# Expert weights of the down projection requested one expert later, and a last expert without the gather that follows it

**Profiler page.** The page is one execution under the profiler, slowest core; times in us unless marked ns, Lnnn a source line. Parts: engine busy times, 40 slices in busy tenths (PEclk is TensorE's granted clock), DMA queues, the critical chain, the costliest instruction groups (busy, mean ns, idle before and its releaser), DMA issues.

```text
span 1304.7 us, 18542 instructions
## 1 busy us (share of the span) xinstructions
PE 1192.7 (91%) x7533; PEld 616.2 (47%) x7533; DVE 484.2 (37%) x744; ACT 248.9 (19%) x350; POOL 5.6 (0%) x10
## 2 busy tenths in 40 slices
PE   6996999999799999999999989899999989899996
PEld 6986998998543333333333333333333333333332
DVE  6846866655422223222222222222222222222224
ACT  5427644534400001000010010000010010000011
POOL 0000100000000000000000000000000000000000
PEclk9998999999989999999999999999999999999998
DMA  8523564552979999999999999999999999999991
GB/s 316 190 97 154 208 206 154 192 186 104 398 327 414 428 430 427 427 430 428 427 429 429 427 429 429 427 429 428 428 428 430 428 428 429 428 428 428 429 427 54
DMA packets 36526, 461.26 MB, mean 354 GB/s; under 512 B 4224, under 2 KB 4240, under 8 KB 5392
## 3 DMA queue, kind: packets, MB, share of 16 engines
q1 hardware_dynamic: 36000, 459.82, 84.7%
q0 software_dynamic: 208, 0.54, 0.2%
q10 hardware_dynamic: 288, 0.46, 0.1%
HBM read 459.76 MB, written 1.05 MB: 353 GB/s over the span
## 4 chain that ended last, share of the span: by engine, by line
DMA 52%; PE 43%; DVE 2%; ACT 1%; issue 1%; SPq 0%; ACTq 0%; DVEq 0%
DMA late<-in_w_gate_up 51%; PE ps L1225 17%; PE ps L1100 5%; PE ps L1101 5%; PE ps L1102 5%; PE ps L1119 2%; PE ps L1121 2%; PE ps L1120 2%; PE ps L1135 1%; PE ps L1276 1%; PE ps L1250 1%; DMA raw<-in_dense 1%; ACT whi L420 1%; PE ps L1284 1%; PE ps L1185 1%
## 5 line engine op out<-in xcount | busy, mean ns | idle before, releaser
L1225 PE MATMUL ps<-late,s 128*64 128x512 f32 x1128 | 515.4, 600 | 65.8 <-DMA late<-in_w_gate_up 64.9
L1226 PE MATMUL ps<-late,s 128*64 128x512 f32 x1128 | 515.4, 600 | 0.0
L1225 PEld LDWEIGHTS ps<-late,s 128*64 128x64 f32 x1128 | 143.6, 137 | 392.3 <-issue 255.1
L987 DVE TENSOR_TENSOR res<-res,ps 128x1024 f32<-128x1024 f32 x66 | 80.6, 1221 | 267.7 <-PE ps L1276 267.7
L1100 PE MATMUL ps<-act_hi,whi 128*128 128x256 f32 x576 | 163.6, 284 | 1.5 <-DVE act_lo L661 1.5
L1101 PE MATMUL ps<-act_lo,whi 128*128 128x256 f32 x576 | 163.0, 283 | 0.0
L1102 PE MATMUL ps<-act_hi,wlo 128*128 128x256 f32 x576 | 163.0, 283 | 0.0
L577 ACT ACTIVATE s<-ps 128x512 f32<-128x512 f32 x64 | 34.7, 594 | 571.7 <-PE ps L1226 571.7
L1226 PEld LDWEIGHTS ps<-late,s 128*64 128x64 f32 x1128 | 143.6, 137 | 0.0
L680 DVE TENSOR_TENSOR wlo<-raw,whi 128x2048 fp32r<-128x2048 f32 x48 | 110.0, 2294 | 73.6 <-ACT whi L420 73.4
L1226 PE MATMUL ps<-raw,s 128*64 128x512 f32 x272 | 123.9, 598 | 0.0
(11 more groups left out here) (175 smaller groups left out, 985.9 us busy)
## 6 DMA issues: line engine op xcount, KB each, us to landing
late<-in_w_gate_up SPq DMA_DIRECT2D x125, 2048.0 KB, 25.5
raw<-in_w_down SPq DMA_DIRECT2D x32, 2048.0 KB, 25.6
raw<-in_dense SPq DMA_DIRECT2D x51, 1024.0 KB, 4.8
late<-in_w_down SPq DMA_DIRECT2D x16, 2048.0 KB, 25.3
s<-in_w_down SPq DMA_DIRECT2D x16, 2048.0 KB, 25.3
raw<-in_w_gate_up SPq DMA_DIRECT2D x2, 2048.0 KB, 10.8
s<-in_w_gate_up SPq DMA_DIRECT2D x1, 2048.0 KB, 13.5
res<-in_x SPq DMA_DIRECT2D x2, 512.0 KB, 5.3
```

The lines of the kernel that those rows point to most:

```text
L987: V.tensor_tensor(res[:, t, :], res[:, t, :], ps[:, OUT_BANK[t]:OUT_BANK[t] + 2, :].rearrange("p b n -> p (b n)"), ALU.add)\
L1225: nc.tensor.matmul(ps[0:SLOTS, bank, :], x_tile, lower, start=start, stop=stop)
L1226: return nc.tensor.matmul(ps[SLOTS:P, bank, :], x_tile, upper, start=start, stop=stop)
```

**Timings so far.**

| what | value |
|---|---|
| median of 3 runs | 1311.43 us (1308.37 to 1311.65) |
| the profiled execution's own time | 1306.64 us |
| its span | 1304.7 us |
| granted TensorE clock over the span | 0.988 |
| TensorE busy (PE) | 1192.7 us, 91% |
| VectorE and ScalarE busy | 484.2 us, 248.9 us |
| expert weight requests | 2048 KB each; gate and up 25.5 us from issue to landing |

**Computes.**

```python
logits = (xn @ w_router + b_router)
top_val, top_idx = lax.top_k(logits, 4)
gates = softmax(top_val)
# for each expert e, with the tokens that chose it (x_e) and their gates g_e
hgu = x_e @ w_gate_up[e] + b_gate_up[e]          # 1024 x 2048: 8.4 MB
g, u = minimum(hgu[:, :1024], 7), clip(hgu[:, 1024:], -7, 7)
hact = (u + 1) * (g * sigmoid(1.702 * g))
y_e = hact @ w_down[e] + b_down[e]               # 1024 x 1024: 4.2 MB
x[tokens of e] += g_e * y_e
out = rms_norm(x, norm_final)
```

**Patch.** Up to expert 15 SyncE asks as before: GU(e + 1), then D(e + 1). It then asks for GU(16), GU(17) and D(16), and from there on for GU(e + 1) and then D(e), to the last three: GU(31), D(30), D(31). The `used` waits of most of the later down requests are left out, since the waits of the gate and up requests ahead of them cover them. In TensorE's last pass the gather for expert 32, which does not exist, is gone, with a semaphore increment in its place; `turn` comes ahead of the down matmuls instead of between their halves; both `output` calls stand behind the wait for `up_biased`. On ScalarE the last sigmoid comes ahead of the last but one copy of the down result.

```diff
--- before.py
+++ after.py
@@ -132,6 +132,7 @@
 PAIRS = ("raw01", "raw23", "scores", "split0", "split1", "split2", "set0", "set1")
 FIRST = ("set0", "raw01", "scores", "raw23")
 LATE = ("split0", "split1", "split2", "set1")
+SHIFT = 7
 
 
 def first_slot(r, k):
@@ -335,15 +336,31 @@
                     for jj in range(DN_CHUNKS // 2):
                         used(r, 0, DN_CHUNKS + DN_CHUNKS * half + 2 * jj + 1)
                         load_down(r, 0, half, jj)
-                with sp.Fori(0, EXPERTS // 2 - 1) as i:
+
+                def next_gate_up(e):
+                    for kk in range(GU_CHUNKS // 2):
+                        used(r, e, 2 * kk + 1)
+                        load_gate_up(LATE[kk], e + 1, kk)
+
+                with sp.Fori(0, SHIFT) as i:
                     for half in range(2):
                         e = i * 2 + (1 + half)
-                        for kk in range(GU_CHUNKS // 2):
-                            used(r, e, 2 * kk + 1)
-                            load_gate_up(LATE[kk], e + 1, kk)
+                        next_gate_up(e)
                         for jj in range(DN_CHUNKS // 2):
                             used(r, e, GU_CHUNKS + 2 * jj + 1)
                             load_down(r, i + 1, half, jj)
+                next_gate_up(2 * SHIFT + 1)
+                next_gate_up(2 * SHIFT + 2)
+                for jj in range(DN_CHUNKS // 2):
+                    load_down(r, SHIFT + 1, 0, jj)
+                with sp.Fori(SHIFT + 1, EXPERTS // 2 - 1) as i:
+                    for half in range(2):
+                        next_gate_up(i * 2 + (1 + half))
+                        for jj in range(DN_CHUNKS // 2):
+                            load_down(r, i + half, 1 - half, jj)
+                for jj in range(DN_CHUNKS // 2):
+                    used(r, EXPERTS - 2, GU_CHUNKS + 2 * jj + 1)
+                    load_down(r, EXPERTS // 2 - 1, 1, jj)
                 with sp.If(r + 1 < n):
                     for kk in range(GU_CHUNKS // 2):
                         if 2 * kk < DN_CHUNKS:
@@ -595,8 +612,8 @@
                     rows_copied(r, e)
                     gate_sigmoid(r * EXPERTS + e)
                     rows_out(r, e, GU_CHUNKS)
+                gate_sigmoid((r + 1) * EXPERTS)
                 rows_copied(r, EXPERTS)
-                gate_sigmoid((r + 1) * EXPERTS)
                 rows_copied(r, EXPERTS + 1, DN_CHUNKS)
             act.preload_act_table(ACT.Sqrt)
 
@@ -1315,9 +1332,8 @@
                 pe.wait_ge(S["bd_added"], TT)
                 turn(r, 0)
 
-                def expert(r, i, half):
-
-                    e = i * 2 + (1 + half)
+                def gates(r, e):
+
                     input_ready(r, e)
                     for k in range(GU_CHUNKS):
                         if k == 2:
@@ -1328,6 +1344,11 @@
                             pe.wait_ge(S["up_biased"], r * EXPERTS + e)
                             output(r, e, 1)
                         gate_up(gate_slot(r, e, k), k)
+
+                def expert(r, i, half):
+
+                    e = i * 2 + (1 + half)
+                    gates(r, e)
                     select(r, e + 1)
                     pe.wait_ge(S["h_ready"], r * EXPERTS + e)
                     for j in range(DN_CHUNKS):
@@ -1340,11 +1361,17 @@
                     expert(r, i, 0)
                     expert(r, i, 1)
                 last_pair = EXPERTS // 2 - 1
-                expert(r, last_pair, 0)
+                gates(r, EXPERTS - 1)
+                pe.sem_inc(S["sel_done"], 1)
+                pe.wait_ge(S["added"], 2 * (r * BLOCKS + EXPERTS - 1) + 2)
+                turn(r, EXPERTS - 1)
+                pe.wait_ge(S["h_ready"], r * EXPERTS + EXPERTS - 1)
+                for j in range(DN_CHUNKS):
+                    down(r, last_pair, 0, j)
                 turn_weights(r, EXPERTS)
-                output(r, EXPERTS, 0)
                 pe.wait_ge(S["up_biased"], (r + 1) * EXPERTS)
-                output(r, EXPERTS, 1)
+                for t in range(TT):
+                    output(r, EXPERTS, t)
                 pe.wait_ge(S["h_ready"], (r + 1) * EXPERTS)
                 down(r, last_pair, 1, 0)
                 down(r, last_pair, 1, 1)
```

**Estimate beforehand.** The prediction took the weight stream at 428 GB/s as the limit, its end unmoved. Down of expert 30 9.8 us earlier plus a gap 2 us shorter made 11.8 us: 1311.4 - 11.8 = 1299.6 us, range 1296 to 1305 us.

**Outcome.** The kernel now needs 1.1% less time.

| | before | changed |
|---|---|---|
| median | 1310.73 us (1308.37 to 1311.65, 4 runs) | 1295.43 us (1294.26 to 1295.83, 4 runs) |
| ratio, 95% interval | | 0.9885 [0.9869, 0.9901] |
| profiled execution, its span | 1306.64 us, 1304.7 us | 1295.35 us, 1293.6 us |
| granted TensorE clock over the span | 0.988 | 0.987 |

The kernel is 15.3 us faster by the medians, and 11.3 us by the two profiled executions.

The account below looks back on a forecast made before the run.

Parts of the forecast that it names:

- The bytes stay the same and the stream stays full: Expert round: weights still move at 428 GB/s, 4.9 us per 2 MB request, and the stream ends at the same time.
- main risk: From the hand-over near expert 16, late down weights drain the queue; at 1 us per pass it ends at 1315 us.
- The down matmuls of expert 30 end 9.8 us earlier, at 1270.5 us: Tail: second-half down weights land at 1266.9 us, matmuls take about 3.6 us, ending at 1270.5 instead of 1280.3 us.
- D(31) did not bind either: Tail: the second half of expert 31's down weights lands at 1276.7 us and hardly binds.
- The gather and the turn lie in waiting time and add nothing: TensorE's last pass: gather of 1.5 us and turn of 1 us fall into waiting time, adding nothing to the 9.8 us.
- The gap between the down matmuls of experts 30 and 31 shrinks from 6 to 4 us: Between the last two downs: expert 31's activation finishes early, so the 6 us wait becomes an estimated 4: 2 us less.
- The time from which the sum was taken: Whole kernel: 1311.4 us was the starting time, from which 11.8 us was subtracted to give 1299.6 us.

**Why the forecast was right about the order of the requests and too small in its size.**

**The main cause.** The kernel became 15.3 us faster by the medians. Two traces, laid over each other by the landing of the weights, show 12.6 us of it (37.8 us from the landing at that place of the stream to the end before, 25.2 us now), and 9.7 of these come from the order of the last requests. The weight stream moves 427 to 430 GB/s in every slice from about 420 us on, and its end did not move. What moved is the work behind its end. Before, only the two down requests of expert 31 stood behind the gate and up weights of expert 31; now the four down requests of experts 30 and 31 do, and these gate and up weights are there two requests, 9.75 us, earlier. With this order alone, and nothing else of the change, the span fell from 1304.7 to 1293.5 us (9.7 us by the order, 1.5 us by a scatter that ran at the full clock) and the median by 9.8 us (ratio 0.9929 [0.9905, 0.9953]). With the edits of the last pass alone, on TensorE and ScalarE, the median fell by 3.4 us (ratio 0.9983 [0.9966, 1.0]).

**The bytes stay the same and the stream stays full: right.** The forecast named as its main risk that the queue would run dry at the hand-over near expert 16. It did not: no slice from the 14th to the 39th falls under 427 GB/s, and moving the hand-over to expert 27 gave a span of 1291.8 us. Asked for later, the down weights now wait longer in the queue: from issue to landing D(30)'s second half took 34.6 us, where such a request took 25.3 to 25.6 us before. The rate of 427 to 430 GB/s on one core is close to the 425 GB/s that the Trainium skill, page "DMA: Bandwidth & Descriptors", section "Measured (HBM→SBUF, 128 partitions, SWDGE, issued from GpSimd)", gives for 16 MB, with the other core of the pair idle.

**The down matmuls of expert 30 end 9.8 us earlier, at 1270.5 us: right.** They ended at 1272.0 us in the changed kernel's trace, whose last landings are 1.5 us later than in the trace before (D(30)'s second half at 1268.4 us, where 1266.9 us was forecast, after a first request for expert weights that came 2.4 us later). Against the landings that is 9.7 us less. With the new order alone, in an execution without that delay, their second half started at 1266.95 us and ended at 1270.6 us. D(31) did not bind either, as forecast: the chain of waits has no DMA after 1268.4 us.

**The gather and the turn lie in waiting time and add nothing: right.** With both still in place and the new order alone, the span was 1293.5 us; with the gather gone, the turn moved and the sigmoid in its old place it was 1293.6 us, from the same first request. The fit is close: with both in place the turn ended at 1266.93 us, 0.02 us before the weights were used.

**The gap between the down matmuls of experts 30 and 31 shrinks from 6 to 4 us: the step that was mis-sized.** It shrank from 6.0 to 3.2 us, 2.9 us where 2 were forecast. Two causes, each seen in traces, carry about half of it each. With ScalarE's last sigmoid put back behind the copy of the down result the gap was 4.5 us and the end 1.4 us later against the landings. The other 1.5 us had not been seen at all: in both traces of the kernel before, TensorE's granted clock fell to 0.50 (1.2 GHz) at the end of the wait ahead of the scatter or right after it, and stayed there through most of the scatter, and its eight matmuls took 3.5 us; in all the kernels with an edit it stayed at 1.00 and they took 1.99 us. The forecast quoted the 3.53 us and put it down to a gap within the scatter; there is none, as the clock of that stretch shows. The Trainium skill, page "TensorE: Matmul & The Clock Gate", section "What's actually happening", says that the clock is gated to 1.2 GHz after idleness and has only the two levels; the trace agrees that the fall follows a wait, of 2.15 us here, but with the new order alone, and with the sigmoid in its old place (2.20 us), a wait as long was followed by no fall. What makes the difference was not tried, so which part of the change, if any, keeps the clock up is not shown.

**The time from which the sum was taken: too high, and the larger part of the miss.** The forecast took 11.8 us off 1311.4 us, the median of three executions, and the four timed beside the changed kernel were about as slow (1310.7 us). All 40 timed executions of the kernel before have a median of 1309.1 us, which is 2.3 us of the 4.2 us by which the forecast was too high. The tail, 12.6 us instead of 11.8 us, is another 0.8 us. With both put right the sum is 1296.5 us, inside the range, and about 1 us more is not found in the traces.

**What stays open: 12.6 us by the traces, 15.3 and 14.5 us by the medians of two sets.** Executions of the kernel before range over 8 us (1305.5 to 1313.6 us). A second trace, of an execution of 1310.9 us, shows the same 38 us from the landing of GU(31) to the end and a delay ahead of the steady stream, with a granted clock of 0.983 over the span instead of 0.988. Of 36 executions of before whose clock is listed, 16 had a clock under 0.985; of eight of the changed kernel, in two sets, none had, though it asks and computes the same up to expert 15. Compared at 0.985 and more the difference is 12.4 us (medians 1307.6 and 1295.1 us). The fall in the tail lowers the mean clock of the kernel before by about 0.001 (an estimate: the 3.5 us of the scatter at half the clock, of 1305 us), so this is a rough sorting. With the new order alone, or with a later hand-over, two of four executions each did show the lower clock and took 1299 to 1300.5 us. Whether the changed kernel meets it more seldom for a reason, or by luck in eight executions, is not shown.

**What to carry to other kernels.**

Where a weight stream at full rate sets the time, look at the order of its last requests: put last those after which the least work is left, and add up, line by line, what follows the last landing. Moving requests past others cost nothing here, as the rate of the slices stayed flat; work cut from a stretch that then waits for data (here a gather of 1.5 us) gave nothing. Change the order early enough: TensorE catches up only by what its pass is shorter than the stream's (26.4 against 29.4 us here), so 9.8 us took more than three passes. Read the granted clock of every stretch on the tail in steps of 2 us: an operation that takes 3.5 us there may be one of 2 us. And before a sum is taken off a median, see whether the traced execution is a typical one (here 1306.6 us against 1311.4 us) and how many executions stand behind the median.

**What the runs showed of the hardware that was not expected.**

- Around waits of the same 2.15 us the clock of TensorE fell to 0.50 in the kernel before, so that the eight matmuls of the scatter took 3.5 instead of 1.99 us, and stayed at 1.00 with the new order alone. The fall was there in both traces of the kernel before, and in none of the six others; four of these had waits of 0.81 us at that place, two of 2.15 and 2.20 us.
- Executions of one kernel differ by up to 8 us, and the mean granted clock goes roughly with it: of the kernel before, those with 0.988 took 1305.5 to 1306.6 us and those with 0.982 to 0.983 took 1309.8 to 1313.6 us. In the two traces of it 3.5 of 4.4 us of difference in span had arisen by 318 us, at the first request for expert weights.
- A 2 MB request took 34.6 us from issue to landing instead of 25.5 us with no loss of rate (427 to 430 GB/s in both kernels): more requests stood ahead of it.
